# Experts' down product as three fp32r products, with the low part of the weights made on GpSimd

### What does this kernel compute?

```python
def hier_moe(xn, w_group, w_expert, w_gate, w_up, w_down):   # top-1 group, then top-2 of its 8 experts
    ...
    def block_fn(args):
        idx, gw, e = args
        xb = x_pad[idx]
        hb = jax.nn.silu(xb @ w_gate[e]) * (xb @ w_up[e])     # D_MODEL 1024 -> EXPERT_FF 256
        return (hb @ w_down[e]) * gw[:, None].astype(xb.dtype) # EXPERT_FF 256 -> D_MODEL 1024
    ...
# in the layer: h = h + hier_moe(...), then rmsnorm(h, final_norm_w)
```

### Which lines change?

The down weights of a slot get a high part in fp32r (ScalarE, a new step at the end of the slot before) and a low part (GpSimd, after the gather of that slot). So does hT: ScalarE writes the high part, VectorE the low. TensorE does three fp32r products in place of one float32 product and waits for the low parts. The buffer of raw down weights is free for the next load once the low part is made. Four of the eight tiles of h are no longer loaded ahead in the experts part; the combine has buffers of its own for them and loads them at its start.

```diff
+HKEPT = 4
...
+        wd_hi, wd_lo = sb("wd_hi", KF, D, dt=F32R), sb("wd_lo", KF, D, dt=F32R)
-        hT = sb("hT", KF, P)
+        hT_hi, hT_lo = sb("hT_hi", KF, P, dt=F32R), sb("hT_lo", KF, P, dt=F32R)
...
                     def down_free():                      # SyncE
-                        sp.wait_ge(E["py"], s * 2 + 2)
+                        sp.wait_ge(E["dlo"], s * 2 + 2)
...
-            for t in range(HB):
+            for t in range(HKEPT):
                 sp.dma_start(kept["h"][t][:], a["h"][t * P:(t + 1) * P, :]).then_inc(kept["loaded"][t], 16)
...
+            def down_lo(n, i):                            # GpSimd
+                for k in range(KF):
+                    pool.wait_ge(E["dhi"], KF * n + k + 1)
+                    pool.nop(nofuse=True)
+                    nc.gpsimd.tensor_tensor(wd_lo[:, k], wd[i % NB][:, k], wd_hi[:, k].bitcast(F32), ALU.subtract)\
+                        .then_inc(E["dlo"], 1)
+            down_lo(0, 0)
...
                         gather(s + NB, i)
+                    with pool.If(s + 1 < count):
+                        down_lo(s + 1, i + 1)
...
+            def down_hi(n, j, i, first=False):            # ScalarE
+                act.wait_ge(E[f"d{i % NB}"], uses(j, i) * 16)
+                if not first:
+                    act.wait_ge(E["py"], KF * n + 2 * NB)
+                for k in range(KF):
+                    A(wd_hi[:, k], wd[i % NB][:, k], ACT.Copy).then_inc(E["dhi"], 1)
...
-                        A(hT[:].rearrange("p k t -> p (k t)"), ph[:, 0:FF], ACT.Copy, scale=0.5).then_inc(E["hT"], 1)
+                        A(hT_hi[:].rearrange("p k t -> p (k t)"), ph[:, 0:FF], ACT.Copy, scale=0.5).then_inc(E["hT"], 1)
...
                         A(y[i % 2][:, 0:GRP], py[0][:], ACT.Copy).then_inc(E["y"], 1)
+                        with act.If(s + 1 < count):
+                            down_hi(s + 1, j, i + 1)
...
                             weights_lo(s + 2, i + 2, (0, 1, 2))   # VectorE
+                        dve.wait_ge(E["hT"], s + 1)
+                        V.scalar_tensor_tensor(hT_lo[:].rearrange("p k t -> p (k t)"), ph[:, 0:FF], 0.5,
+                                               hT_hi[:].rearrange("p k t -> p (k t)").bitcast(F32), ALU.mult, ALU.subtract)\
+                            .then_inc(E["hTlo"], 1)
...
-                        pe.wait_ge(E["hT"], s + 1)                # TensorE
+                        pe.wait_ge(E["hTlo"], s + 1)
                         pe.wait_ge(E["y"], 2 * s + 2)
-                        pe.wait_ge(E[f"d{i}"], uses(j, i) * 16)
+                        pe.wait_ge(E["dlo"], KF * s + KF + 2 * NB)
...
                             for k in range(KF):
-                                last = mm(py[q][:], hT[:, k, :], wd[i][:, k, q * GRP:(q + 1) * GRP],
-                                          start=(k == 0), stop=(k == KF - 1))
+                                mm(py[q][:], hT_hi[:, k, :], wd_hi[:, k, cols], start=(k == 0), stop=False)
+                                mm(py[q][:], hT_hi[:, k, :], wd_lo[:, k, cols], start=False, stop=False)
+                                last = mm(py[q][:], hT_lo[:, k, :], wd_hi[:, k, cols], start=False, stop=(k == KF - 1))
...
+                if t >= HKEPT:                            # combine, SyncE
                     sp.dma_start(ht[i][:], a["h"][t * P:(t + 1) * P, :]).then_inc(E[f"h{i}"], 16)
```

More of the change, by code:

```diff
@@ L1692, in experts @@
         py = [ctx.enter_context(nc.psum_tensor(f"e_py{i}", [P, GRP], F32)) for i in range(2)]
-        names = ["zero", "tok", "gi", "oi", "px", "xhi", "xlo", "whi", "wlo", "pgu", "th", "g", "h", "ph", "hT", "py", "y"] \
+        names = ["zero", "tok", "gi", "oi", "px", "xhi", "xlo", "whi", "wlo", "pgu", "th", "g", "h", "ph", "hT", "hTlo", "dhi", "dlo", "py",
+                 "y"] \
             + [f"{n}{i}" for i in range(1, NB) for n in ("gu", "d")]
@@ L1832, in _ @@
             x_evac(1, 1)
+            down_hi(0, 0, 0, first=True)
             with act.Fori(0, NSLOT // NB) as j, act.If(j * NB < count):
@@ L1860, in _ @@
             V.memset(th[1][:], 0.0).then_inc(E["py"], 2 * NB)
+            V.memset(y[0][:, 0:GRP], 0.0).then_inc(E["dlo"], 2 * NB)
             count = load_count(dve)
@@ L1899, in _ @@
                             weights_lo(s + 2, i + 2, (0, 1, 2))
+                        dve.wait_ge(E["hT"], s + 1)
+                        V.scalar_tensor_tensor(hT_lo[:].rearrange("p k t -> p (k t)"), ph[:, 0:FF], 0.5,
+                                               hT_hi[:].rearrange("p k t -> p (k t)").bitcast(F32), ALU.mult, ALU.subtract)\
+                            .then_inc(E["hTlo"], 1)
+                        with dve.If(s + 2 < count):
                             x_evac(s + 2, i + 2)
@@ L1951, in _ @@
                             x_transposes(s + 2, j, i + 2)
-                        pe.wait_ge(E["hT"], s + 1)
+                        pe.wait_ge(E["hTlo"], s + 1)
                         pe.wait_ge(E["y"], 2 * s + 2)
-                        pe.wait_ge(E[f"d{i}"], uses(j, i) * 16)
+                        pe.wait_ge(E["dlo"], KF * s + KF + 2 * NB)
+                        pe.nop(nofuse=True)
                         for q in range(2):
+                            cols = slice(q * GRP, (q + 1) * GRP)
                             for k in range(KF):
-                                last = mm(py[q][:], hT[:, k, :], wd[i][:, k, q * GRP:(q + 1) * GRP],
-                                          start=(k == 0), stop=(k == KF - 1))
+                                mm(py[q][:], hT_hi[:, k, :], wd_hi[:, k, cols], start=(k == 0), stop=False)
+                                mm(py[q][:], hT_hi[:, k, :], wd_lo[:, k, cols], start=False, stop=False)
+                                last = mm(py[q][:], hT_lo[:, k, :], wd_hi[:, k, cols], start=False, stop=(k == KF - 1))
                             last.then_inc(E["py"], 1)
@@ L1968, in combine @@
         NB = HB
-        tab, wn, eps, ht = kept["gates"], kept["wn"], kept["eps"], kept["h"]
+        tab, wn, eps, ht = kept["gates"], kept["wn"], kept["eps"], kept["h"] + [sb(f"h{i}", D) for i in range(HKEPT, NB)]
         yt = [sb(f"y{i}", 2, D) for i in range(NB)]
@@ L1982, in _ @@
                     sp.wait_ge(E[f"out{i}"], 16 * (t // NB))
+                if t >= HKEPT:
                     sp.dma_start(ht[i][:], a["h"][t * P:(t + 1) * P, :]).then_inc(E[f"h{i}"], 16)
+                if t >= NB:
                     sp.wait_ge(E["s2"], t - NB + 1)
@@ L2082, in prefetched @@
     sb = lambda name, *shape: ctx.enter_context(nc.sbuf_tensor("k_" + name, [P, *shape], F32))
-    return dict(h=[sb(f"h{i}", D) for i in range(HB)], wn=sb("wn", D), eps=sb("eps", 6),
+    return dict(h=[sb(f"h{i}", D) for i in range(HKEPT)], wn=sb("wn", D), eps=sb("eps", 6),
                 loaded=[nc.alloc_semaphore(f"k_h{i}") for i in range(HB)], params=nc.alloc_semaphore("k_params"))
```

### Where does the old version spend its time?

One profiled execution on the slowest core, in us unless ns is written; L12 is line 12 of the kernel. 1 busy time (PEld: TensorE's weight loads), 2 busy tenths in 40 slices (PEclk: granted clock), 3 DMA queues, 4 the chain that ended last, 5 costly groups with the idle time before them and its releaser, 6 DMA issues. The chain is left out here.

```text
span 2292.2 us, 46689 instructions
## 1 busy us (share of the span) xinstructions
PE 2033.5 (89%) x16028; PEld 1598.8 (70%) x16028; DVE 1479.5 (65%) x2593; ACT 1106.8 (48%) x1831; POOL 370.7 (16%) x364
## 2 busy tenths in 40 slices
PE   5999989999789999999995999839999999999940
PEld 4877878778668787787883888736777676666620
DVE  5664746657467566474663667667777767676747
ACT  4454535445455444453543333225666655555536
POOL 0201102020011020110200000013343222222200
PEclk9999999999899999999996999869999999999975
DMA  3202011021211120201104444249999999999858
GB/s 110 62 21 66 29 57 38 20 65 29 102 38 38 33 62 20 65 29 55 40 20 169 150 153 146 92 164 374 368 361 357 366 362 352 355 359 349 333 228 367
DMA packets 104860, 367.11 MB, mean 160 GB/s; under 512 B 18640, under 2 KB 43408, under 8 KB 80144
## 3 DMA queue, kind: packets, MB, share of 16 engines
q1 hardware_dynamic: 77072, 297.85, 36.1%
q0 software_dynamic: 20736, 41.99, 4.7%
q10 hardware_dynamic: 6912, 25.17, 2.7%
HBM read 331.34 MB, written 67.14 MB: 174 GB/s over the span
## 5 line engine op out<-in xcount | busy, mean ns | idle before, releaser
L969 PE MATMUL ps<-hT_hi,W_hi 128*128 128x512 f32 x1024 | 430.1, 420 | 19.3 <-issue 19.1
L971 PE MATMUL ps<-hT_hi,W_lo 128*128 128x512 f32 x1024 | 405.1, 396 | 0.0
L970 PE MATMUL ps<-hT_lo,W_hi 128*128 128x512 f32 x1024 | 404.9, 395 | 0.0
L1868 DVE TENSOR_TENSOR e_w_lo<-e_wgu,e_w_hi 128x1024 fp32r<-128x1024 f32 x192 | 229.4, 1221 | 145.2 <-ACT e_w_hi L1814 138.7
L1814 ACT ACTIVATE e_w_hi<-e_wgu 128x1024 fp32r<-128x1024 f32 x192 | 196.8, 1055 | 194.5 <-DMA e_wgu<-in_w_up 133.1
L969 PEld LDWEIGHTS ps<-hT_hi,W_hi 128*128 128x128 f32 x1024 | 195.7, 191 | 66.3 <-issue 31.0
L1931 PE MATMUL e_gu<-e_w_hi,e_x_hi 128*128 128x512 f32 x512 | 227.2, 444 | 8.5 <-DVE e_x_lo L1875 8.5
L971 PEld LDWEIGHTS ps<-hT_hi,W_lo 128*128 128x128 f32 x1024 | 195.4, 191 | 42.9
L970 PEld LDWEIGHTS ps<-hT_lo,W_hi 128*128 128x128 f32 x1024 | 196.2, 192 | 34.1 <-issue 1.9
L1933 PE MATMUL e_gu<-e_w_hi,e_x_lo 128*128 128x512 f32 x512 | 202.0, 394 | 0.0
L1932 PE MATMUL e_gu<-e_w_lo,e_x_hi 128*128 128x512 f32 x512 | 200.9, 392 | 0.0
(11 more groups left out here) (373 smaller groups left out, 3852.8 us busy)
## 6 DMA issues: line engine op xcount, KB each, us to landing
e_wgu<-in_w_gate SPq DMA_DIRECT2D x48, 1024.0 KB, 9.2
e_wgu<-in_w_up SPq DMA_DIRECT2D x48, 1024.0 KB, 21.7
e_wd<-in_w_down SPq DMA_DIRECT2D x48, 1024.0 KB, 16.0
W<-in_w_proj SPq DMA_DIRECT2D x65, 512.0 KB, 3.6
k_wgu<-in_w_gate SPq DMA_DIRECT2D x16, 1024.0 KB, 8.8
k_wgu<-in_w_up SPq DMA_DIRECT2D x16, 1024.0 KB, 21.0
k_wd<-in_w_down SPq DMA_DIRECT2D x16, 1024.0 KB, 15.8
c_y<-tmp_y SPq DMA_DIRECT2D x16, 1024.0 KB, 14.8
```

Source lines behind the costliest of these rows:

```text
L969: mm(out, l_hi, r_hi, start=(k == 0), stop=False)
L970: mm(out, l_hi, r_lo, start=False, stop=False)
L971: return mm(out, l_lo, r_hi, start=False, stop=(k == KD - 1))
L1868: V.tensor_tensor(by_gate(part_of(w_lo, q)), raw_part(i, q), by_gate(part_of(w_hi, q)).bitcast(F32), ALU.subtract).then_inc(E["wlo"], 1)
```

### What were the times without the change?

| what | value |
| --- | --- |
| median of 3 runs | 2294.84 us (2292.51 to 2299.47) |
| the profiled execution's own time | 2293.82 us |
| its span | 2292.2 us, mean granted clock 0.948 |
| busy over the span | PE 89%, VectorE 65%, ScalarE 48%, GpSimd 16% |
| experts' down product (L1957) | 175.3 us of PE, as recorded |
| high parts of gate and up (L1814), 128x1024 on ScalarE | 1055 ns one |
| low parts of gate and up (L1868), 128x1024 on VectorE | 1221 ns one |
| weights of one expert | 3 transfers of 1024 KB |

### What happened to the run time?

Run time went up by 16.5%.

The changed kernel takes 2672.9 us (2672.49 to 2675.56, 4 runs), the kernel before in the same runs 2293.68 us: a ratio of 1.165, with a 95% interval from 1.163 to 1.167. It is slower by 379 us; the forecast was 2485 us, in a range from 2415 to 2555.

The account below looks back on a forecast made before the run. A ring through GpSimd was taken to bound the changed kernel at 13.3 us a slot against 10.4: 186 us over 64 slots, plus 4 us for loading h in the combine, giving 2485 us, range 2415 to 2555.

Parts of the forecast that it names:

- The ring: Expert slot: down product, scatter, gather, two GpSimd subtractions, next down product; 13.3 us against 10.4 before, 186 us in all.
- the gather's issue: GpSimd, after the scatter of y: issue of the x gather ends 5.95 us after the end of a down product.
- The slot before: Expert stage of the kernel before: some 670 us for 64 slots, about 10.4 us a slot.
- the product at full clock: TensorE's down product: twelve fp32r products, one each 0.23 us, take 2.75 us and close the ring.
- a lower clock could add more: TensorE, waiting about 4 us in each slot, could get a lower granted clock; no size given.
- two subtractions in 4.5 us: GpSimd's low part of the down weights: two 128x1024 subtractions after the gather, 2.25 us each.
- VectorE's one extra instruction hides: VectorE in each slot: its one added instruction fits inside the 13.3 us and adds no time.
- the saving on TensorE: Down product: 2.75 us in place of 3.61, about 0.9 us per slot, of which DMA lets through about 0.5.
- ScalarE's copies hide: ScalarE in each slot: its two copies end before the gather does and add no time.
- four tiles of h would cost a few us in the combine: Combine: four tiles of h, 2 MB, now load there, up to 6 us; 4 taken.

Follow-up runs that it names:

- subtraction first, earlier low part: Changed kernel, GpSimd's subtraction ahead of scatter and gather, and VectorE's low part of hT made after two of its three subtractions: 2485.8 us, ratio 1.081.

### Why was the prediction wrong in size and right in direction?

**The cause.** The kernel became slower because TensorE's down product waits in nearly every slot for a subtraction that GpSimd makes only after the scatter of the y which TensorE produced just before. With the two subtractions moved from GpSimd to VectorE, and nothing else changed, the kernel took 2319.39 us in place of 2672.9, with 2294.94 us before. That brings back 353 of the 379 us. In the changed kernel TensorE waited 62 times for that subtraction, 271 us in all, and the wait also took its clock down. The place of the subtraction behind the scatter is not the whole of it: put ahead of scatter and gather, still on GpSimd, it brought back only 98 us, as other waits took over.

**The ring was forecast, and it was too short by 3.2 us.** The prediction added up a slot from the end of one down product to the end of the next: 5.95 us until scatter and gather are issued, 4.5 for two subtractions, 0.1, and 2.75 for the product, 13.3 us in all. Typical slots of the changed kernel show 5.2, 5.7, 0.15 and 5.5 us: 16.5. Over all slots it was 16.09 us (1013.6 us for 63), against 10.20 before, which makes 371 us. The forecast was 186. The order of the steps and who waits for whom came out as forecast. Two of its sizes were too small, and one, the gather's issue, was 0.7 us too large, as the small copy ahead of it took 0.20 us and not 1.09. The slot before, taken as 10.4 us, was 10.20.

**First mis-sized term: the product at full clock, 2.75 us.** It measured 5.5 us: twelve products 0.427 us apart, at a granted clock of 0.50, that is 1.2 GHz, behind 4.3 us in which TensorE did nothing. The prediction knew of that wait of about 4 us and said only that a lower clock could add more, leaving it out of the sum, though the term lies in the ring and counts once for each of 64 slots. With four needless float32 products put into the wait, 3.6 us of work, the down product was back at 0.23 us a step and the kernel took 2547.48 us: 125 us faster for doing more. The Trainium skill, in TensorE: Matmul & The Clock Gate, section "Wait — 56ns, not 53.3ns?", gives a start-to-start distance of N / 1.2 GHz while the array is cold, 426.7 ns for 512 columns, and about 215.7 ns warm. The trace agrees for the low level (427 ns a step); at the high level it shows 228 ns.

**Second mis-sized term: two subtractions in 4.5 us.** They took 5.7 us, 2.84 each on average. At the end of the stage, where VectorE has no weights left to subtract, two of them took 4.65 and 4.71 us. The prediction took 2.25 each on the ground that VectorE rests in part of the time. In truth VectorE's third subtraction of a slot fell on GpSimd's first: it took 3.3 us in place of 1.2, and GpSimd's 3.3 in place of 2.4. VectorE's fourth, beside GpSimd's second, took 1.8. On average VectorE's went from 1.22 to 1.88 us. The Trainium skill, in SBUF — State Buffer, section "SBUF: two separate sides", says that VectorE and GpSimd share a pair of ports under an exclusive lock, which a VectorE instruction with two SBUF inputs also takes when GpSimd reads SBUF; the instruction that starts first keeps the pair and the other is blocked. The trace agrees in part: VectorE's, the later of the two by 0.2 us, was held up, but GpSimd's, the earlier one, took 0.9 us longer too.

**Contention alone is not the cause.** The kernel before, with two such subtractions per slot on GpSimd that nobody waits for and with the same four tiles of h fewer, took 2304.81 us, a ratio of 1.003. The engines met less there, with VectorE's subtraction at 1.38 us on average and not 1.88, and the idle subtraction reads one tile twice, so contention as strong as in the change but with nobody waiting was not run. What the runs show is that it costs where someone waits. With the subtractions put ahead of scatter and gather the kernel took 2574.64 us, and TensorE waited for the low part of hT, behind three VectorE subtractions stretched from 3.49 to 6.18 us. The forecast that VectorE's one extra instruction hides was thus true only because GpSimd was later still: in the changed kernel it ended at 1912.3, less than 2 us before GpSimd at 1914.2.

**What was right.** That the saving on TensorE would not be seen; that ScalarE's copies hide; that four tiles of h would cost a few us in the combine (4 forecast, 6.6 measured between the last copy of y and the end). The sum of a slot with the measured terms is 13.3 - 0.7 + 1.2 + 2.7 = 16.5 us: the gather's issue, the subtractions, the product.

### What carries over to other kernels?

Before an engine is given work that another one waits for, lay out the ring: what stands ahead of that work in its queue, and what that in turn waits for. If the ring leaves TensorE idle for some us in each turn, price TensorE's part of the ring at both clock levels and put the slower one into the sum, not into the range. Work that is nearly free on a mostly idle engine (10 us lost with nobody waiting) can cost a great deal once it is waited for: some 350 us here, with what the waits did to the clock.

### What did the runs show of the hardware that was not expected?

- The clock fell after waits shorter than the 4.3 us. With a wait of 2.87 us the product began at full rate and fell to half rate 1.3 us after TensorE had resumed (0.23 us a step, then 0.43). Waits of 0.99 us (subtraction on VectorE) and 1.04 us (wait filled) left it at full rate: the granted clock was 1.00 from 1700 to 2100 us in both kernels. The length of the wait alone did not decide it: after one of 1.82 us (subtraction first, earlier low part) the rate fell within 0.7 us, after one of 1.78 us near the end of the changed kernel it did not.
- Filling a wait with work makes a kernel faster: 3.6 us of unread float32 products per slot took 125 us off the time.
- VectorE and GpSimd slow each other on float32 subtractions with both inputs in SBUF: from 1.22 to 1.88 us on VectorE and from about 2.35 to 2.84 us on GpSimd, as averages. The loss is not spread evenly: where they met, a VectorE one took 3.3 us beside a GpSimd one of 3.3. In one late slot of the changed kernel, where GpSimd's two came without a gather ahead of them, a VectorE one took 5.46 us and ended 1.1 us after the second of GpSimd's, and these took 2.4 us each.
